# Down biases' products moved ahead of the expert loop, and the final normalisation split between two engines

### Which function is being tuned?

```python
def moe_ffn(h, w_router, b_router, w_gate_up, b_gate_up, w_down, b_down):
    ...
    def expert_block(args):
        xe, e = args
        gu = xe @ w_gate_up[e] + b_gate_up[e]
        gate = jnp.minimum(gu[:, :D_FF_2], SWIGLU_LIMIT)
        up = jnp.clip(gu[:, D_FF_2:], -SWIGLU_LIMIT, SWIGLU_LIMIT)
        act = (up + 1.0) * gate * jax.nn.sigmoid(SWIGLU_ALPHA * gate)
        return act @ w_down[e] + b_down[e]
    ...
    yb = yb * row_w[:, None].astype(yb.dtype)
    out = jnp.zeros_like(tok_ext).at[row_tok].add(yb)[:n_tok]

# end of second_block
        x = x + g2 * moe_ffn(h2, ...)
    return rmsnorm(x, final_norm_w)   # x * rsqrt(mean(x*x) + EPS) * final_norm_w
```

### Which lines change?

The four products of the down biases (two row tiles by two halves) stand ahead of the expert loop, behind a wait for `b_gained`, instead of behind it. At the end VectorE multiplies each piece of the sum by the norm's row as soon as its squares are summed, without the factor 1/rms; then VectorE multiplies the left halves by the factor and ScalarE the right halves, in place in SBUF. The stores keep their order and wait for the new signals.

```diff
@@ def experts(self):
         self.before_experts()
+        nc.tensor.wait_ge(*s.at("b_gained", 0))
+        for m in range(MT):
+            for h in range(2):
+                rows = self.bias_rows(m, h)
+                nc.tensor.matmul(self.bank[4 + 2 * m + h][:, :], self.WT[rows, :], self.b_down[rows, :], start=False,
+                                 stop=False)
         workers = (nc.scalar.engine, nc.tensor.engine, nc.vector.engine)
@@ def pe_end(self):
-        pe.wait_ge(*self.s.at("b_gained", 0))
-        for m in range(MT):
-            for h in range(2):
-                rows = self.bias_rows(m, h)
-                pe.matmul(self.bank[4 + 2 * m + h][:, :], self.WT[rows, :], self.b_down[rows, :], start=False, stop=False)
@@ def act_end(self):
+        for m in range(MT):
+            right = self.end[:, m, 512:D]
+            act.wait_ge(*at("rowed", m, 1))
+            act.wait_ge(*at("rstd", "end", m))
+            act.activation(right, right, ACT.Copy, scale=self.stat[:, 12 + m:13 + m]).then_inc(*up("final_right", m))
@@ def dve_end(self):
         for m in range(MT):
-            r = self.stat[:, 12 + m:13 + m]
-            dve.wait_ge(*at("rstd", "end", m))
             for h in range(2):
                 cols = slice(h * 512, (h + 1) * 512)
-                dve.scalar_tensor_tensor(self.end[:, m, cols], self.bank[4 + 2 * m + h][:, :], r, self.row[:, cols],
-                                         ALU.mult, ALU.mult).then_inc(*up("final", m, h))
+                if h == 0:
+                    dve.wait_ge(*at("sum_sq", "end", m, 0))
+                else:
+                    dve.wait_ge(*at("sum_sq", "end", m, 1))
+                dve.tensor_tensor(self.end[:, m, cols], self.bank[4 + 2 * m + h][:, :], self.row[:, cols],
+                                  ALU.mult).then_inc(*up("rowed", m, h))
+        for m in range(MT):
+            left = self.end[:, m, 0:512]
+            dve.wait_ge(*at("rowed", m, 0))
+            dve.wait_ge(*at("rstd", "end", m))
+            dve.tensor_scalar(left, left, self.stat[:, 12 + m:13 + m], None, ALU.mult).then_inc(*up("final_left", m))
@@ def sp_end(self):
-                sp.wait_ge(*at("final", m, h))
+                sp.wait_ge(*at("final_right" if h else "final_left", m))
```

### What does the profiler show before the change?

The page is one execution under the profiler, slowest core; times in us unless marked ns, Lnnn a source line. Parts: engine busy times, 40 slices in busy tenths (PEclk is TensorE's granted clock), DMA queues, the critical chain, the costliest instruction groups (busy, mean ns, idle before and its releaser), DMA issues.

```text
span 2498.8 us, 31859 instructions
## 1 busy us (share of the span) xinstructions
PE 2442.8 (98%) x12972; PEld 1660.6 (66%) x12972; DVE 1097.9 (44%) x1780; ACT 906.5 (36%) x1446; POOL 167.5 (7%) x162
## 2 busy tenths in 40 slices
PE   8999999999999999999999999999999999999998
PEld 7888678888887688898977888444444444444443
DVE  5446565455455755467866645211112111111111
ACT  5436454444454554466654643211101010111111
POOL 0000200000002000041600000000000000000000
PEclk9999999999999999999999999999999999999999
DMA  7556765555556665443522347999999999999997
GB/s 272 185 169 208 288 215 189 182 196 191 181 201 234 248 229 185 139 152 119 170 101 85 132 146 272 409 429 431 431 430 431 431 430 431 431 431 431 431 430 324
DMA packets 72805, 688.33 MB, mean 275 GB/s; under 512 B 8338, under 2 KB 8482, under 8 KB 12288
## 3 DMA queue, kind: packets, MB, share of 16 engines
q1 hardware_dynamic: 69696, 675.98, 69.3%
q0 software_dynamic: 3008, 10.95, 1.3%
HBM read 683.76 MB, written 1.05 MB: 274 GB/s over the span
## 4 chain that ended last, share of the span: by engine, by line
PE 81%; DMA 9%; DVE 5%; ACT 3%; issue 2%; POOL 0%; SPq 0%; DVEq 0%; ACTq 0%
PE bank L446 39%; PE bank L3013 21%; DMA work<-in_stream 4%; DMA ring<-in_stream 4%; PE bank L2960 4%; PE bank L1916 4%; PE bank L3002 2%; PE bank L484 2%; ACT split_r L401 1%; DVE work L1974 1%; PE bank L2316 1%; PE bank L764 1%; DVE ring_r L412 1%; PE bank L487 1%; DMA work<-in_b_gate_up 1%
## 5 line engine op out<-in xcount | busy, mean ns | idle before, releaser
L412 DVE TENSOR_TENSOR ring_r<-ring,split_r 128x2048 fp32r<-128x2048 f32 (+1 forms) x211 | 474.7, 2273 | 344.9 <-ACT split_r L401 344.8
L446 PE MATMUL bank<-split_r,xT_r 128*128 128x512 f32 (+1 forms) x1760 | 546.5, 388 | 2.2 <-ACT work L1417 2.1
L401 ACT CAST split_r<-ring 128x2048 fp32r<-128x2048 f32 (+1 forms) x228 | 429.2, 1903 | 159.2 <-PE bank L446 125.0
L446 PEld LDWEIGHTS bank<-split_r,xT_r 128*128 128x128 f32 x1760 | 329.0, 188 | 71.4 <-ACT work L1417 2.9
L446 PE MATMUL bank<-ring_r,xT_r 128*128 128x512 f32 (+1 forms) x880 | 339.6, 386 | 0.0
L446 PE MATMUL bank<-split_r,work_r 128*128 128x512 f32 x960 | 300.9, 391 | 0.5 <-DVE ring_r L412 0.5
L3013 PE MATMUL bank<-ring,work 128*64 128x512 f32 x1152 | 259.4, 599 | 4.4 <-DMA ring<-in_stream 2.7
L446 PEld LDWEIGHTS bank<-split_r,work_r 128*128 128x128 f32 x960 | 180.2, 188 | 38.0 <-DVE ring_r L412 0.9
L446 PE MATMUL bank<-ring_r,work_r 128*128 128x512 f32 x480 | 186.8, 389 | 0.0
L446 PEld LDWEIGHTS bank<-ring_r,xT_r 128*128 128x128 f32 x880 | 165.5, 188 | 31.9
L3013 PEld LDWEIGHTS bank<-ring,work 128*64 128x64 f32 x1152 | 79.3, 137 | 153.8 <-issue 146.2
(11 more groups left out here) (407 smaller groups left out, 3046.5 us busy)
## 6 DMA issues: line engine op xcount, KB each, us to landing
ring<-in_stream SPq DMA_DIRECT2D x256, 1024.0 KB, 5.1
ring<-in_stream SPq DMA_DIRECT2D x72, 2048.0 KB, 26.9
split<-in_stream SPq DMA_DIRECT2D x48, 2048.0 KB, 27.7
xT<-in_stream SPq DMA_DIRECT2D x24, 2048.0 KB, 27.3
work<-in_stream SPq DMA_DIRECT2D x24, 2048.0 KB, 28.1
x<-in_stream SPq DMA_DIRECT2D x24, 1024.0 KB, 25.3
work<-in_stream SPq DMA_DIRECT2D x24, 1024.0 KB, 28.2
row<-in_rows POOLq DMA_DIRECT2D x6, 512.0 KB, 4.7
```

Of the source, the lines that this page charges most:

```text
L401: act.copy(hi, self.part(half, self.ring)).then_inc(*up("half_hi", half.h))
L412: dve.tensor_tensor(self.part(half, self.ring_lo), self.part(half, self.ring), hi.bitcast(F32), ALU.subtract).then_inc(*up("half_lo", half.h))
L446: mm = self.nc.tensor.matmul(out, a[x][a_at], w[y][w_at], start=start and n == 0, stop=stop and n == 2)
```

### How long did it take before?

| | us |
|---|---|
| median of 3 runs | 2500.29 (2497.29 to 2500.68) |
| profiled execution | 2500.09 |
| its span | 2498.8 |
| PE busy | 2442.8 (98%) |
| DVE / ACT / POOL busy | 1097.9 / 906.5 / 167.5 |
| bytes read from HBM | 683.76 MB, 274 GB/s over the span |

### What happened to the run time?

The kernel needs nearly the same time, 0.13% more.

| | before | changed |
|---|---|---|
| median, us (22 runs each) | 2500.07 (2495.74 to 2502.99) | 2502.52 (2500.72 to 2507.8) |
| ratio, 95% interval | | 1.0013 (1.0007 to 1.0019) |
| profiled execution, us | 2500.09 | 2505.93 |
| its span, us | 2498.8 | 2504.6 |

The changed kernel takes 2.45 us more by the medians, and some 3.2 us by the estimated ratio, whose interval is 1.7 to 4.8 us. Its profiled execution is one of its longest, 3.4 us above its median, so the two spans are not simply subtracted. The traces are compared piece by piece instead.

The account below looks back on a forecast made before the run. The prediction took the weight stream, near 431 GB/s and advancing as TensorE frees slots, to bound the expert loop. Its terms, +3.2 - 0.1 - 0.2 = +2.9 us, gave 2502.9 us, range 2499.8 to 2505.6.

Parts of the forecast that it names:

- The loop's start: Before the expert loop: TensorE waits for the gated biases, adds the products, then begins the pair; +3.2 us.
- the first refill: First load into a freed weight slot, issued when the first pair ends; it and every later release move about 3.2 us.
- The products: The biases' products on TensorE, now between the wait and the first pair; 1.14 us.
- The pair: The loop's first 16 matmuls on TensorE; again 5.00 us, ending at about 1583.7 instead of 1580.54.
- The stream does not catch up: Expert loop: the weight stream has no spare rate, so all of the 3.2 us is expected at the end.
- the strongest rival in the prediction: Queued loads at 1580 leave no gap and the end gains 0.8 us; about 2499.4 us, no separate chance given.
- Its other half: Rival's claim for the kernel's end: it gains its whole 0.8 us of arithmetic; no separate chance given.
- The end: After the loop: 0.1 us gained from the products leaving, 0.2 us from the last store going out earlier.
- The arithmetic: At the end: row products end at 2494.9, first left half scaled about 2495.5, last scaling ends near 2495.9.
- an issue: Issuing one store at the end, now back to back: 2.40 less three multiplies of 0.7, or 0.3 us.
- The sum: Whole kernel: +3.2 at the loop's start, -0.1 and -0.2 at the end, giving +2.9 us.

Follow-up runs that it names:

- the new end alone: Against the changed kernel, the biases' products go back behind the loop and the new split of the end stays; 2499.08 us against 2498.71, ratio 1.0000.

### Why was the prediction right?

The main cause: ahead of the expert loop TensorE now waits for the gated down biases, which VectorE forms last of its preparations. That wait delays the first release of a weight slot by 3.7 us in the two traces. In the changed kernel's trace the DMA engines run out of loads and stand idle for some 4 us, and the weight stream, which then runs at about 431 GB/s until its last load, never makes it good. With only the products moved ahead, and the old end, it took 2503.22 us against 2498.71; with the wait alone added to the old kernel 2504.79 against 2498.71; with the products ahead of the loop and the biases gated early it took 2497.66 against 2498.68. The change measured 2502.52 us against 2500.07, a ratio of 1.0013 (1.0007 to 1.0019).

**The loop's start: right in kind, near in size.** The prediction followed TensorE's wait for the gated biases, added the products and then the first pair of 16 matmuls, and had the first refill 3.2 us late. The traces show 3.72 us, counted from the last TensorE product that both kernels run ahead of the change. Three terms were off and partly made up for each other:

- The products were counted at 1.14 us, their duration behind the loop. They took 2.09 us ahead of it, behind 3.9 us in which TensorE stood idle, at a granted clock of 0.50, which is 1.2 GHz. With the biases gated early the same products ran at a granted clock of 1.00 and took 1.14 us.
- The pair was counted at 5.00 us. It took 4.50, as the clock rose while it ran. At 1.00 throughout, as in the runs with the new end alone and with the biases gated early, it takes 3.65 us.
- 0.15 us between VectorE's end and TensorE's start were not counted.

The trace before had, by chance, a pair that ran partly at 0.50 (5.00 us). Where the clock had stayed up (3.65 us), the wait costs more: first refill 5.8 us after the last common product without the wait, 10.7 to 10.9 with it. By these traces the first refill is so delayed by 3.5 to 5 us, an estimate from differences between single executions; one profile of the old kernel shows only one of these cases. The Trainium skill, in TensorE: Matmul & The Clock Gate, Part 1, says that "the default state is throttled, and activity releases the throttle"; the trace of the changed kernel agrees, with 0.50 behind the idle time and 1.00 once the products and the first quarter or so of the pair had run. One trace shows it less plainly: in the run with the wait alone the granted clock fell from 1.00 to 0.50 at 1570, while matmuls ran without a gap.

**The stream does not catch up: right, and shown.** The prediction held that the stream has no spare rate behind the late refill. From the first refill to the last scatter it took 908.0 to 910.1 us in seven traces in which the first refill lay between 5.8 and 17.2 us after the same product. With eight more VectorE operations in front of the gain, the refill went 6.6 us later still and the kernel took 2509.82 us, 6.6 more than the 2503.22 with the products ahead alone. How the delay reaches the end is less plain than the prediction has it. The first wait of TensorE for a chunk in the loop comes only here, in the kernel before and in the changed one:

```profile
2152.84 3.65 PE L3013 MATMUL bank<-split,work 128*64 128x512 f32 x16 [0.28 <-DMA split<-in_stream]
2158.36 3.65 PE L3013 MATMUL bank<-split,work 128*64 128x512 f32 x16 [0.89 <-DMA split<-in_stream]
```

In the 328 us from there TensorE stands idle for 10.0 us in all, in both kernels. A late start of TensorE alone would have fitted into these waits; that is an inference from the rows, and no run parts the two. The idle time of the DMA engines does not fit in: in the 45 us from the last common product on they moved 400 GB/s before and 353 in the changed kernel, which by an estimate from the 431 GB/s is 4.9 us of streaming lost.

The first half of the strongest rival in the prediction, that earlier loads would bridge the gap, is refuted by the DMA share: 0.80 in the 2 us around the first refill's arrival before, 0.00 for 3 us in the changed kernel. Its other half, an end 0.8 us shorter, is refuted below.

**The end: wrong in sign, too small to matter.** The prediction gave the end of the kernel 0.3 us in all. Taking the products away from the last scatter did bring 0.2 us: it now starts 0.75 us after the start of VectorE's last scaling instead of 0.95. But from the scatter to the end the new order takes 9.18 us against 8.67, and the same 9.18 with the new end alone. The prediction rightly saw that the stores would be issued back to back, and put the last one at 0.2 us earlier. In fact its issue starts 6.6 us after the scatter in both kernels. The arithmetic came out as forecast: the first half is scaled 5.2 us after the scatter began, where the prediction has 5.4. Two terms of the sum were mis-sized: an issue was counted at 0.3 us, and took 0.44 back to back against 0.34 spaced out; and the landing was left out, so taken as equal, while the last stores of the new order took up to 2.6 us, where each of the old order took 2.0. The cause of the longer landing was not tried by itself; what the traces show is that the four were issued within 1.82 us instead of 2.40. Behind it stands the order of VectorE's work: the first half is scaled only after all four row products, at 2500.15, though its factor was there at 2499.07. So the first store leaves 0.7 us later than in the old order, in which a multiplication ended every 0.7 us behind the factor and each store, 0.34 us to issue, kept pace.

The sum was + 2.9 us; + 2.45 was measured by the medians, with an interval of 1.7 to 4.8. That the two lie so close is in part luck: in the traces the start cost 3.7 us and the end 0.3, so 4.0 in all, and at the start a product term that was 0.95 us too small met a pair that was 0.5 us too large. The forecast of 2502.9 also stands 0.1 us below 2500.09, the profiled execution, plus 2.9.

### What carries over to other kernels?

Work moved "out of the tail" into the place before a loop brings its waits with it: look up when its inputs are ready there, not only how long it takes. In a stream that runs at its full rate to the end, a late release that lets the DMA engines fall idle is paid hundreds of microseconds later, even where TensorE does not wait for data in between, while arithmetic saved in the tail is worth only what reaches the last store. If the operation has to stand ahead, form its inputs first; here, with the old end, that alone took back the whole loss of the move.

### What did the runs show of the hardware that was not expected?

- A wait ahead of a loop on TensorE also seems to uncover the entry of the loop, which the traces do not record: 1.45 us passed between the end of VectorE's gain and the first matmul with the wait alone, and with the products between them only 0.72 us more, although these took 2.09 us.
- Four stores of 256 KB, issued within 1.82 us, took 0.35 to 0.46 us each to issue and 2.0 to 2.6 us to land; issued 0.7 us apart they took 0.33 to 0.35 and 2.0 us.
- VectorE's scaling of 128x512 fp32 in SBUF took 0.48 us; a product of two such tiles took 0.69 us with both in SBUF (the gain of the biases) and 0.7 us with one in PSUM (the sum by the row). The Trainium skill, in VectorE: DVE Perf Modes, Mode 2×_2P, gives fp32 `tensor_scalar` from SBUF two elements a cycle and `tensor_tensor` one; the two durations agree in direction. On ScalarE the scaling of the same shape out of SBUF took 0.71 us, against 0.60 for the squares out of PSUM.
- GpSimd's second power (the factor 1/rms of the second row tile) took 0.67 us in both kernels with the new end, against 0.56 before; VectorE's scaling in SBUF ran beside it. That one slowed the other was not tried by itself.
